# First block: queries and keys computed in turned form, with the rotation applied there by ScalarE and VectorE

### What is the reference?

```python
def apply_rotary(t, cos, sin):
    t1, t2 = jnp.split(t.astype(jnp.float32), 2, axis=-1)
    c = cos[None, :, None, :]
    s = sin[None, :, None, :]
    return jnp.concatenate([t1 * c - t2 * s, t1 * s + t2 * c], axis=-1)

# in hybrid_mixer: 512 tokens of width 1024, heads of 64
    proj = jnp.einsum('bsd,de->bse', xn, w_in)
    q_a, k_a, v_a, q_r, k_r, v_r, g_r, gate_logits = jnp.split(proj, IN_SPLIT_POINTS, axis=-1)
...
    q_a = apply_rotary(q_a.reshape(B, S, n_a, HEAD_DIM), cos, sin).reshape(B, S, ATTN_GROUPS, ATTN_HEADS_PER_GROUP, HEAD_DIM)
    k_a = apply_rotary(k_a.reshape(B, S, n_a, HEAD_DIM), cos, sin).reshape(B, S, ATTN_GROUPS, ATTN_HEADS_PER_GROUP, HEAD_DIM)
...
    for g, (window, dilation) in enumerate(ATTN_PAIRS):
        o, l = dilated_window_attention(q_a[:, :, g], k_a[:, :, g], v_a[:, :, g], dilation, window // (2 * dilation))
...
    q_r = apply_rotary(q_r.reshape(B, S, RET_HEADS, RET_QK_DIM), cos, sin).transpose(0, 2, 1, 3)
    k_r = (apply_rotary(k_r.reshape(B, S, RET_HEADS, RET_QK_DIM), cos, sin) * (RET_QK_DIM ** -0.5)).transpose(0, 2, 1, 3)
```

### Which lines change?

All queries and keys but the first unit's queries and the retention's keys are computed turned: the weights stand and the 512 tokens move, so that a job gives 128 columns (two heads) by 512 tokens, with head dimensions on partitions. The rotation is then done there. Within a head the two halves of 32 partitions change places: ScalarE copies two of the four blocks of 32 partitions from PSUM to the other place, VectorE multiplies the other two by the sine straight from PSUM into theirs, multiplies the whole by the cosine, multiplies ScalarE's two blocks by the sine, and adds. The sum goes to where the scores read it. Tables of cosine and sine in that form (`T`) are loaded once. The "rot" entries of these jobs go, and the jobs alone take the three banks in turn; VectorE does the rotation at the fifth chunk of the following job (`rope`). ScalarE's splitting of the next unit begins at the sixth chunk of a unit's second job, where it began at the second chunk of the third. The transposes that turn a finished attention tile back (`back`) come three chunks after their pair's values and not right behind them.

```diff
@@ -105,6 +106,9 @@
     from_middle = np.where(row < SPAN, SPAN - row, row - (SPAN - 1))
     parts["rel"] = np.concatenate([rel, from_middle * np.ones((P, 1))], 1)
+    ang = (np.arange(S)[None].astype(np.float32) * inv[np.arange(P) % (DH // 2)][:, None]).astype(np.float32)
+    parts["cos_turned"] = np.cos(ang)
+    parts["sin_turned"] = np.where(p % DH < DH // 2, -1, 1) * np.sin(ang)
     at = 0
@@ -564,6 +570,13 @@
             nc.vector.tensor_tensor(t4[:, :, :, half:DH], s4[:, :, :, 0:half], over(sin[:, half:DH]), ALU.mult)
             nc.vector.tensor_tensor(d4, s4, over(cos), ALU.mult).then_inc(Z.taken_dve, 1)
+
+        class T:
+            lay = Arena(extra, 2 * KC * P)
+            tables = extra[:, lay.at:lay.at + 2 * S]
+            cos, sin = lay(S), lay(S)
+            swapped = lay(2, S)
+            assert lay.at <= UNIT
 
@@ -800,6 +813,8 @@
         FIRST_ROT = 2
 
+        BACK_AFTER = 3
+
         class Mixer:
@@ -813,11 +828,13 @@
                 self.attention, self.first, self.apart, self.leaves, self.merges = attention, first, apart, leaves, merges
                 self.roped = [n for n, (kind, _, _, _) in enumerate(jobs) if kind != "v"]
+                self.by_rows = [n for n in self.roped if jobs[n][0] not in ("q", "k")]
+                self.turned0 = before.turned0 + len(before.by_rows) if before else 0
                 self.entries = []
...
                 for n in range(len(jobs)):
                     self.entries.append(("job", n))
-                    if n - 1 in self.roped:
+                    if n - 1 in self.by_rows:
                         self.entries.append(("rot", self.roped.index(n - 1)))
@@ -839,29 +856,48 @@
                         if self.before is None and (e, c) == (FIRST_ROT + 1, 3):
                             yield "rot", FIRST_ROT
+                        if c == 4 and unroped is not None:
+                            yield "rope", unroped
+                            unroped = None
                         p, off = divmod(at - self.first, self.apart)
...
                             if 1 <= p <= pairs:
                                 yield "turn", p - 1
-                            if 2 <= p <= pairs and tile_of_pair(self.attention, p - 2) is not None:
-                                yield "back", tile_of_pair(self.attention, p - 2)
                             if p < pairs:
                                 yield "scores", p
-                        if pairs and off == 2 and p == pairs + 1:
-                            yield "back", NT - 1
+                        if pairs and off == BACK_AFTER and 2 <= p <= pairs + 1 and tile_of_pair(self.attention, p - 2) is not None:
+                            yield "back", tile_of_pair(self.attention, p - 2)
                         at += 1
+                    if k in self.roped and k not in self.by_rows:
+                        unroped = e
                     if self.leaves is not None and k == 2:
...
                     if self.merges and 3 <= k < 3 + NT:
                         yield "merge", k - 3
-                assert not pairs or self.first + self.apart * (pairs + 1) + 2 < at
+                if unroped is not None:
+                    yield "rope", unroped
+                assert not pairs or self.first + self.apart * (pairs + 1) + BACK_AFTER < at
 
             def job(self, e):
                 return self.jobs[self.entries[e][1]]
+
+            def kept_count(self, m):
+
+                order = [k if what == "rot" else self.roped.index(k) for what, k in self.entries if what == "job" and k in self.roped and k not in self.by_rows or what == "rot"]
+                return self.rots0 + order.index(m) + 1
+
+            def turned_count(self, m):
+
+                return self.turned0 + self.by_rows.index(self.roped[m]) + 1
+
+            def rotated(self, m):
+
+                dst = self.heads[m // NT][:, m % NT]
+                return dst.rearrange("p (r k) -> p k r", r=STRIDE) if self.permuted else dst
 
@@ -871,7 +907,7 @@
                 what, k = self.entries[e]
                 if what == "rot":
-                    eng.wait_ge(Z.turned_kept, self.rots0 + k + 1)
+                    eng.wait_ge(Z.turned_kept, self.kept_count(k))
                 elif what == "y_turn":
@@ -886,7 +922,8 @@
             base = U_ATT + 3 * ORDER.index(g)
             values = [ENDS] + [SHIFTED[i] for i in range(1, NT)] if g == 0 else [tokens(i, True) for i in range(NT)]
-            jobs = [(kind, base + j, i, tokens(i, False)) for j, kind in enumerate("qk") for i in range(NT)]
+            first = "q by rows" if g == ORDER[0] else "q"
+            jobs = [(kind, base + j, i, tokens(i, False) if kind == "q by rows" else None) for j, kind in enumerate((first, "k")) for i in range(NT)]
             jobs += [("v", base + 2, i, toks) for i, toks in enumerate(values)]
@@ -896,7 +933,7 @@
 
         def mixer_ret():
-            jobs = [(kind, U_REST + j, i, tokens(i, False)) for j, kind in enumerate("qvkv") for i in range(NT)]
+            jobs = [(kind, U_REST + j, i, None if kind == "q" else tokens(i, False)) for j, kind in enumerate(("q", "v", "k by rows", "v")) for i in range(NT)]
             dsts = [X.vr_low[:, i, :] for i in range(NT)] + X.vr_high
@@ -918,8 +955,12 @@
                     if toks == ENDS and c == 0:
                         pe.wait_ge(ends_ready, 1)
-                    ins = products(ps[:, dense_bank(e), :], [tokens_of(x, toks, c) for x in range(2)], [w[:, c, :] for w in chunks_of_unit(u)],
-                                   start=(c == 0), stop=(c == KC - 1))
+                    flags = dict(start=(c == 0), stop=(c == KC - 1))
+                    if toks is None:
+                        ins = products(ps[:, dense_bank(e), :], [x[:, c, :] for x in (xnT_high, h_low)],
+                                       [w[:, c, i * P:(i + 1) * P] for w in chunks_of_unit(u)], weights_left=True, **flags)
+                    else:
+                        ins = products(ps[:, dense_bank(e), :], [tokens_of(x, toks, c) for x in range(2)], [w[:, c, :] for w in chunks_of_unit(u)], **flags)
                     if c == KC - 1:
@@ -941,7 +982,7 @@
                 elif what == "scores":
                     if k == 0:
-                        pe.wait_ge(Z.turned_kept, M.rots0)
+                        pe.wait_ge(Z.roped, M.rots0)
                         pe.wait_ge(Z.taken_act, M.acts0)
@@ -967,8 +1008,13 @@
                     m = M.roped.index(n)
                     v.wait_ge(Z.proj_ready, M.jobs0 + n + 1)
-                    if M.rots0 + m >= 2:
-                        v.wait_ge(Z.turned, M.rots0 + m - 1)
+                    if n not in M.by_rows:
+                        if unmerged is not None:
+                            last_merge_dve(v, link, unmerged)
+                            unmerged = None
+                        continue
+                    if m >= 2 and M.roped[m - 2] in M.by_rows:
+                        v.wait_ge(Z.turned, M.turned_count(m - 2))
                     rope(ps[:, dense_bank(k[0]), :], X.tmp, X.rot[:, m % 2, :], cos[:, m % NT], sin[:, m % NT], HEADS)
@@ -977,7 +1023,7 @@
                     elif M.before is None and m < 2 * NT - 1:
                         next(decays)
-                    if M.merges and m >= NT:
+                    if M.merges:
                         i = m - NT
@@ -985,6 +1031,27 @@
                         last_merge_dve(v, link, unmerged)
                         unmerged = None
+                elif what == "rope":
+                    m = M.roped.index(M.entries[k][1])
+                    v.wait_ge(Z.turned_kept, M.kept_count(m))
+                    if m >= 2 and M.roped[m - 2] in M.by_rows:
+                        v.wait_ge(Z.turned, M.turned_count(m - 2))
+                    nc.vector.scalar_tensor_tensor(out=X.rot[:, m % 2, :], in0=ps[:, dense_bank(k), :], scalar=M.scales[m // NT], in1=T.cos,
+                                                   op0=ALU.mult, op1=ALU.mult)
+                    swapped = T.swapped[:, m % 2, :]
+                    for to in BY_DVE:
+                        frm = quadrant(to ^ 1)
+                        ins = nc.vector.scalar_tensor_tensor(out=T.swapped[quadrant(to), m % 2, :], in0=ps[frm, dense_bank(k), :], scalar=-M.scales[m // NT],
+                                                             in1=T.sin[frm], op0=ALU.mult, op1=ALU.mult)
+                    ins.then_inc(Z.taken_dve, 1)
+                    link(nc.vector.tensor_tensor(swapped[DH:], swapped[DH:], T.sin[DH:], ALU.mult))
+                    v.wait_ge(Z.taken_dve, M.rots0 + m + 1)
+                    dst = M.rotated(m)
+                    terms = [x.rearrange("p (k r) -> p k r", r=STRIDE) if M.permuted else x for x in (X.rot[:, m % 2, :], swapped)]
+                    nc.vector.tensor_tensor(dst, terms[0], terms[1], ALU.add).then_inc(Z.roped, 1)
+                    v.wait_ge(Z.roped, M.rots0 + m + 1)
```

(41 more changed lines are left out.)

### What does the profiler show before the change?

The page is one execution under the profiler, slowest core; times in us unless marked ns, Lnnn a source line. Parts: engine busy times, 40 slices in busy tenths (PEclk is TensorE's granted clock), DMA queues, the critical chain, the costliest instruction groups (busy, mean ns, idle before and its releaser), DMA issues.

```text
span 2764.5 us, 36703 instructions
## 1 busy us (share of the span) xinstructions
PE 2609.5 (94%) x14300; PEld 1850.6 (67%) x14300; DVE 1228.3 (44%) x2436; ACT 875.8 (32%) x1663; POOL 856.3 (31%) x1166
## 2 busy tenths in 40 slices
PE   9999999999988888888888899999999999999999
PEld 7888777888533343333334367788888886888887
DVE  6433745225633333333333357653431576644422
ACT  4433335322211111111111144553333445433332
POOL 5343434552000000000000043345555435345554
PEclk9999999999999999999999999999999999999999
DMA  4223122336999999999999952122332222123322
GB/s 162 76 102 105 71 76 77 104 122 248 411 427 427 429 428 429 428 429 428 429 428 428 427 186 71 52 92 92 107 107 92 96 93 61 62 92 109 105 92 77
DMA packets 128951, 571.99 MB, mean 207 GB/s; under 512 B 11184, under 2 KB 58672, under 8 KB 103984
## 3 DMA queue, kind: packets, MB, share of 16 engines
q1 hardware_dynamic: 123568, 560.82, 51.3%
q10 hardware_dynamic: 5248, 9.32, 1.0%
HBM read 565.86 MB, written 4.26 MB: 206 GB/s over the span
## 4 chain that ended last, share of the span: by engine, by line
PE 68%; DMA 23%; DVE 4%; ACT 2%; POOL 1%; issue 1%; SPq 0%; ACTq 0%; POOLq 0%; DVEq 0%
PE ps L392 43%; DMA wide<-in_moe_w 16%; PE ps L1573 8%; DMA arena<-in_moe_w 7%; PE ps L2094 3%; PE ps L2073 2%; PE ps L2063 1%; PE ps L2114 1%; PE ps L673 1%; PE ps L708 1%; PE ps L689 1%; PE ps L2080 1%; POOL ring_r L349 1%; PE ps L3229 1%; PE ps L1349 1%
## 5 line engine op out<-in xcount | busy, mean ns | idle before, releaser
L349 POOL TENSOR_TENSOR ring_r<-ring,ring_r 128x256 fp32r<-128x256 f32 (+2 forms) x1136 | 837.7, 776 | 1812.6 <-ACT ring_r L332 1812.6
L392 PE MATMUL ps<-xnT_r,ring_r 128*128 128x512 f32 (+1 forms) x1664 | 483.9, 374 | 0.0
L392 PE MATMUL ps<-ring_r,xnT_r 128*128 128x512 f32 (+1 forms) x1296 | 412.6, 389 | 3.0 <-DVE xn_r L3175 2.5
L392 PEld LDWEIGHTS ps<-xnT_r,ring_r 128*128 128x128 f32 x1664 | 304.4, 188 | 56.8 <-issue 1.3
L392 PE MATMUL ps<-ring_r,arena_r 128*128 128x512 f32 x1392 | 324.8, 391 | 0.2 <-POOL ring_r L349 0.2
L392 PE MATMUL ps<-xn_r,ring_r 128*128 128x512 f32 (+1 forms) x832 | 310.2, 373 | 0.0
L332 ACT ACTIVATE ring_r<-ring 128x1024 fp32r<-128x1024 f32 (+2 forms) x284 | 272.1, 1025 | 86.5 <-DMA ring<-in_w_down 65.9
L392 PEld LDWEIGHTS ps<-ring_r,arena_r 128*128 128x128 f32 x1392 | 260.3, 188 | 57.1 <-issue 2.2
L392 PEld LDWEIGHTS ps<-ring_r,xnT_r 128*128 128x128 f32 x1296 | 251.0, 200 | 49.8 <-issue 5.7
L2094 PE MATMUL ps<-wide,arena 128*32 128x512 f32 x752 | 192.3, 658 | 92.4 <-DMA wide<-in_moe_w 92.4
L2094 PEld LDWEIGHTS ps<-wide,arena 128*32 128x32 f32 x752 | 53.2, 118 | 229.8 <-issue 229.8
(11 more groups left out here) (405 smaller groups left out, 3493.8 us busy)
## 6 DMA issues: line engine op xcount, KB each, us to landing
wide<-in_moe_w SPq DMA_DIRECT2D x143, 2048.0 KB, 32.9
arena<-in_moe_w SPq DMA_DIRECT2D x46, 2048.0 KB, 32.9
ring<-in_w_in SPq DMA_DIRECT2D x22, 2048.0 KB, 8.3
ring<-in_w_up SPq DMA_DIRECT2D x20, 2048.0 KB, 8.6
ring<-in_w_down SPq DMA_DIRECT2D x10, 2048.0 KB, 7.6
ring<-in_w_in SPq DMA_DIRECT2D x16, 512.0 KB, 5.0
ring<-in_w_ret_branch SPq DMA_DIRECT2D x2, 2048.0 KB, 8.8
ring<-in_w_out SPq DMA_DIRECT2D x2, 2048.0 KB, 11.4
```

The lines of the kernel that those rows point to most:

```text
L349: ins = nc.gpsimd.tensor_tensor(ring_r[:, q % 2, piece], ring[:, q % 2, piece], ring_r[:, 2 + q % 2, piece].bitcast(F32), ALU.subtract)
L392: ins = nc.tensor.matmul(bank, left, right, start=(start and k == 0), stop=(stop and k == 2))
```

### What were the times without the change?

| what | before |
| --- | --- |
| time, median of 3 (lowest to highest) | 2760.56 us (2760.05 to 2761.34) |
| the profiled execution: its own time, its span | 2766.55 us, 2764.5 us |
| TensorE busy, share of the span | 2609.5 us, 94% |
| VectorE, ScalarE, GpSimd busy | 1228.3, 875.8, 856.3 us |
| granted TensorE clock, mean | 0.987 |
| the chain that ended last | PE 68%, DMA 23%, DVE 4%, ACT 2% |
| TensorE's transposes of "rot" (L933) | 128, from 30.3 to 361.0 us |

### What happened to the run time?

Change in run time: +0.27%.

| what | before | changed |
| --- | --- | --- |
| time, median of 9 (lowest to highest) | 2760.72 us (2759.91 to 2762.09) | 2769.71 us (2767.07 to 2771.96) |
| ratio, 95% interval | | 1.0027 (1.0018 to 1.0035) |
| span of the profiled execution | 2764.5 us | 2767.6 us |
| first product of the units behind the four mixers | 381.51 us | 389.62 us |
| VectorE, ScalarE busy in the whole span | 1228.3, 875.8 us | 1267.1, 891.9 us |

The account below looks back on a forecast made before the run. TensorE was taken to bound the changed stretch, busy for all of 170 to 330 us. 2760.6 us less 10.6 for exchanges plus 1.5 of new waits gave about 2751.5 us, 8 times in 10 between 2746.5 and 2757.

Parts of the forecast that it names:

- TensorE's own saving: On TensorE, 24 of 32 exchanges of four transposes go, each said to lose 0.44 us: 10.6 us less.
- The transposes back are neither added nor removed, and I count nothing for them: The transposes turning finished attention tiles back move by three chunks; claimed to cost nothing, as their number stays the same.
- 1.5 us of new TensorE waits: Allowance of 1.5 us, added to the time, for TensorE waiting at places where attention crowds VectorE.
- VectorE's passes: VectorE's turned rotation: five passes over 512 columns, 3.6 us a tile for 2.3 before, 31 us more over 24 tiles.
- Both engines have room on average: From 170 to 330 us VectorE has 88 us and ScalarE 63 us of work in 160, so both have idle time.
- The rival that the forecast named: VectorE-ScalarE waits within a tile cost TensorE 1 us for each of twenty turned tiles: 9.4 us up, 2770 us; slower 0.05.

### Why was the prediction wrong?

The main cause of the slower time is a line of the change that the forecast priced at nothing: the transposes that turn a finished attention tile back come three chunks later. In the retention mixer this carries them past the end of a job, and VectorE's last merge of the tile, which is tied to the end of the job, comes eight chunks later, just ahead of the products that need its PSUM bank. TensorE waited 9.1 us for three merges, and the clock granted to it fell to 0.50 behind each, another 6.8 us. With this one move made alone in the kernel before, the time rose from 2760.56 to 2770.33 us (ratio 1.0037, 1.0023 to 1.0052): TensorE waited the same 5.7 us for the second and third merge, with 3.4 us of clock behind them. The first wait, 3.5 us, needs the turned queries too (below). With the move undone in the retention mixer alone, the changed kernel took 2760.23 us, and with the merge done where the transposes stand, 2760.84 us: either repair takes out the 9 us, and neither brings the gain.

- **TensorE's own saving: right.** The forecast took 0.44 us from each of the 24 exchanges (four transposes that turn a finished tile of queries or keys) that go, 10.6 us. A stretch with one exchange less went from 12.17 to 11.72 us. In the kernel with the merge done where the transposes stand, -10.6 us and the waits and clock listed below add up to +0.3 us; its mixers end 0.1 us later than before and its time is 0.28 us above.
- **"The transposes back are neither added nor removed, and I count nothing for them": the step that failed.** Their work is the same, but what hangs on their place is not: above all VectorE's merge. In the attention mixers it is also ScalarE's copy of the turned-back tile, which now stands behind the next pair's exponentials in ScalarE's order; TensorE waited 3.3 us for it. That wait isn't the move's alone: with the move and nothing else it doesn't appear, and with ScalarE's weight splits put back to their old places its longest part fell from 2.5 to 0.6 us.
- **"1.5 us of new TensorE waits" for the places where attention crowds VectorE: too small.** VectorE's passes were sized nearly right, 3.9 us a tile for 3.6. But even with the merge in its place, 4.2 us at the first retention tile and 3.3 us for ScalarE's copies were left, with 3.4 us of clock: 10.9 us, as much as the exchanges had given. The first tile's wait hangs on the turned queries of the retention, which VectorE rotates while it also merges: with those four tiles computed by rows again (tokens on partitions, turned by exchanges) TensorE waited for no merge and the mixers ended 2.9 us earlier. Whether the longer passes or the waiting for ScalarE's copies made VectorE late there is not shown. The late move was not a slip, either: with the transposes back at their old place everywhere, TensorE waited 7.4 us for ScalarE's copies and the kernel took 2763.61 us.
- **"Both engines have room on average": true and no use.** From 170 to 330 us VectorE had 105 us of work in 160, and TensorE still waited 3.5 us for its first merge. What counted was the order in which each engine's queue came to the one instruction that TensorE needed.
- **The clock was left out.** The forecast priced a wait at its own length. Here the 9.1 us for the merges cost 15.9 us, because half the clock followed them. The Trainium skill's page "TensorE: Matmul & The Clock Gate", section "Part 1: The HAM clock gate", says that a monitor sets the clock by how busy TensorE has lately been, and that it has two states, half and full; the trace agrees, with 0.50 from 304 to 306 us and 1.00 before the wait.
- **The rival that the forecast named**, VectorE and ScalarE waiting for each other within a tile until it reaches TensorE, gave the right time (2770 us) by chance: VectorE did wait 36 us for ScalarE's copies, and the turned rotation helped to make the first merge late, but with the rotation kept and only the merge put back in its place the time fell to 2760.84 us.
- **Together:** -10.6 us of exchanges, 12.8 us of new waits from 100 to 390 us (2.5 + 0.4 + 0.8 + 3.5 + 3.1 + 2.6) and 6.8 us of clock make +9.0 us. A wait of 0.7 us that the kernel before had at the end of the mixers is gone, which leaves 8.3; the mixers end 8.1 us later, and the time is 9.0 us up.

What stays open: with the retention's queries by rows the mixers ended 2.7 us ahead of the kernel before, but the time was 2764.77 us, where TensorE stood 5.4 us behind the experts with no releaser in the profile. A packet of an instruction queue falls into that stretch, but one does in the same stretch of the kernel before too, which has no such gap. So the cause of the gap is open, and so is whether the change can be made to pay: no kernel here was clearly faster than before.

### What carries over to other kernels?

When a change moves an instruction, list what other engines do "at the next such point" after it, and count the steps to the consumer on each engine's own queue: three steps on one engine were eight on another. Idle time on average doesn't say that an engine in program order comes to the needed instruction in time; read the slack of that instruction from the timeline (here 5.2 us from the merge's start to the values, of which 2.2 us were its own passes). A wait of about 3 us on a busy TensorE can cost half as much again or double through the clock (here waits of 3.5, 3.1 and 2.6 us were followed by 1.7, 3.4 and 1.7 us of lost clock), so a few short waits can eat a saving spread over many tiles.

### What did the runs show of the hardware?

- Gaps of nearly the same length were followed by the low clock or not: 2.47 us at 139.72 us in the changed kernel left the clock at 1.00, 2.49 us at 139.93 us in the kernel with the merge at the transposes back brought a mean of 0.83 from 138 to 148 us. One of 2.0 us (ending at 228.58 us, with the transposes back early) brought 0.83 as well, and one of 3.08 us left the clock at 1.00 when the move was made alone (ending at 332.17 us) and brought 0.66 over 10 us in the changed kernel (ending at 331.01). So the lost clock behind a wait of this length can't be read from its length.
- A VectorE pass over 32 partitions that writes to another 32 costs what one over 128 does: 0.681 us for 32x512, 0.689 us for 128x512. The Trainium skill's page "Vector Engine (DVE) Microarchitecture Reference", section "3.8 The reshape front-end and per-opcode configuration", calls such moves across quadrants free; the trace agrees so far that the narrow pass with the move takes no longer than the wide one in place, but it saves nothing either. No run here has a narrow pass that stays in place.
- The closing sum of a tile, with both operands in SBUF, took 0.69 us where its columns aren't permuted and GpSimd is idle (at 292.55 us in the changed kernel) and 1.07 us where they are permuted (at 152.75 us). While GpSimd split weights it took 1.10 us (at 275.36 us, not permuted) and 1.52 us (at 142.31 us, permuted). The passes that read PSUM stayed between 0.68 and 0.69 us throughout.
